# A two-layer trunk kernel: the fourth modulation piece of the gate stage goes to PSUM bank 6 instead of bank 7

### Which function is being tuned?

```python
m = (jax.nn.silu(cond) @ w_mod + b_mod)[:, None, :]      # six pieces of 1024
sh1, sc1, g1, sh2, sc2, g2 = ...
# layer 0, retention heads:
o = o * lax.rsqrt(jnp.mean(o * o, axis=-1, keepdims=True) + EPS)
ret_out = (silu(g) * o.reshape(b, L, RET_V_W))
out = jnp.concatenate([ret_out, gm_out], axis=-1) @ w_out
x = x + g1 * mix
```

### Which lines change?

```diff
@@ -710,7 +710,7 @@   (TensorE's program)
         g_unit(4)
         modulation(*MODS_GATE[2], 7)
         g_unit(5)
-        modulation(*MODS_GATE[3], 7)
+        modulation(*MODS_GATE[3], 6)
         g_unit(6)
         g_unit(7)
@@ -1529,7 +1529,7 @@   (VectorE's program)
         for m in range(8):
             gate(m)
             if m in (4, 5):
-                modulation(*MODS_GATE[m - 2], 7)
+                modulation(*MODS_GATE[m - 2], 11 - m)
```

### Where does the old version spend its time?

The page is one execution under the profiler, slowest core; times in us unless marked ns, Lnnn a source line. Parts: engine busy times, 40 slices in busy tenths (PEclk is TensorE's granted clock), DMA queues, the critical chain, the costliest instruction groups (busy, mean ns, idle before and its releaser), DMA issues.

```text
span 664.6 us, 12270 instructions; the slowest of 8 cores (660.5 to 664.6 us)
## 1 busy us (share of the span) xinstructions
PE 625.1 (94%) x4207; PEld 373.3 (56%) x4207; DVE 369.2 (56%) x782; ACT 312.5 (47%) x563; POOL 45.3 (7%) x87
## 2 busy tenths in 40 slices
PE   0789999999899999999999999999999999999994
PEld 0245644567556655666566666666556566444583
DVE  0374543854735476666996115988857666312134
ACT  0746754466515497776121114333668777411011
POOL 1000011100101000000000000010000000000000
PEclk9999999999989999999999999999999999999998
DMA  8999999826999995693999999899955487640013
GB/s 233 155 169 205 226 178 153 148 103 117 179 166 171 172 167 111 101 167 69 159 170 170 172 172 172 152 167 173 166 109 98 95 126 136 107 77 1 0 63 129
DMA packets 18877, 93.04 MB, mean 140 GB/s; under 512 B 2432, under 2 KB 6912, under 8 KB 9216
## 3 DMA queue, kind: packets, MB, share of 16 engines
q0 software_dynamic: 11088, 78.78, 71.1%
q1 hardware_dynamic: 7728, 13.47, 6.3%
HBM read 164.73 MB, written 6.29 MB: 257 GB/s over the span
## 4 chain that ended last, share of the span: by engine, by line
PE 85%; DMA 7%; DVE 3%; issue 3%; ACT 1%; DVEq 0%; SPq 0%; POOL 0%; ACTq 0%; POOLq 0%
PE ps L725 53%; PE ps L377 16%; PE ps L907 13%; DMA ring<-l_w_mod 5%; DMA xT<-xin 2%; DVE bst L1426 1%; PE ps L457 1%; DVE xT L1669 0%; PE ps L395 0%; PE ps L575 0%; PE ps L475 0%; PE ps L453 0%; ACT sqo L1025 0%; PE ps L542 0%; PE ps L394 0%
## 5 line engine op out<-in xcount | busy, mean ns | idle before, releaser
L725 PE MATMUL ps<-hT,ring 128*128 128x512 bf16 (+1 forms) x1408 | 232.5, 327 | 0.5 <-DVE wbias L1600 0.3
L725 PEld LDWEIGHTS ps<-hT,ring 128*128 128x128 bf16 x1408 | 137.6, 98 | 91.1 <-issue 3.0
L1602 DVE TENSOR_TENSOR tq<-ps,rstd 128x256 f32<-128x256 f32 (+1 forms) x160 | 87.0, 555 | 61.3 <-ACT aT L1204 40.1
L1201 ACT ACTIVATE rl<-tq,wbias 128x256 f32<-128x256 f32 (+1 forms) x128 | 76.4, 606 | 28.0 <-DVE tq L1602 26.8
L725 PE MATMUL ps<-aT,ring 128*128 128x512 bf16 (+1 forms) x512 | 84.2, 326 | 0.0
L907 PE MATMUL ps<-aT,ring 128*128 128x512 bf16 (+1 forms) x512 | 83.9, 326 | 0.0
L1296 DVE SCALAR_TENSOR_TENSOR prod<-ring,scB 128x1024 bf16<-128x1024 bf16 x64 | 76.0, 1217 | 0.0
L1189 ACT ACTIVATE hT<-xT,Amod 128x256 bf16<-128x256 f32 (+1 forms) x48 | 26.8, 605 | 90.9 <-DVE xT L1566 90.9
L907 PEld LDWEIGHTS ps<-aT,ring 128*128 128x128 bf16 x512 | 50.1, 98 | 33.5
L725 PEld LDWEIGHTS ps<-aT,ring 128*128 128x128 bf16 x512 | 49.9, 98 | 32.3
L1566 DVE SCALAR_TENSOR_TENSOR xT<-ps,mod,xT 128x256 f32<-128x256 f32 (+1 forms) x48 | 28.6, 614 | 54.9 <-PE ps L725 53.4
(11 more groups left out here) (150 smaller groups left out, 630.1 us busy)
## 6 DMA issues: line engine op xcount, KB each, us to landing
ring<-l_ffn_w POOLq DMA_DIRECT2D x32, 1024.0 KB, 14.1
ring<-l_w_mod POOLq DMA_DIRECT2D x24, 1024.0 KB, 16.8
ring<-l_w_in POOLq DMA_DIRECT2D x14, 1024.0 KB, 18.6
xT<-xin SPq DMA_DIRECT2D x4, 768.0 KB, 10.2
ns<-Sfp SPq DMA_DIRECT2D x12, 256.0 KB, 2.4
ring<-l_w_out POOLq DMA_DIRECT2D x4, 768.0 KB, 13.0
xo<-xoth SPq DMA_DIRECT2D x2, 1024.0 KB, 19.7
ring<-l_w_out POOLq DMA_DIRECT2D x2, 1024.0 KB, 14.4
```

The costliest lines, as they stand in the source:

```text
L725: inst = pe.matmul(PS[b][:, 0:width], w[:, k, m * 128:(m + 1) * 128], rhs(k), start=(first and k == ks[0]), stop=(last and k == ks[-1]))
L1201: act.activation(rl[:, m % 2, a:b_], tq[m % 3][:, a:b_], AF.Relu, bias=wbias[2 * l][:, m, c:c + 1]).then_inc(*ac.up("relu", l, m, gi))
L1602: dve.tensor_tensor(out[:, a:b_], PS[b][:, 0:b_ - a], rstd[:, a:b_], OP.mult).then_inc(*ve.up(*sig, gi))
```

### How fast was the old version?

| | |
|---|---|
| median of 3 runs | 662.69 us (662.53 to 663.21) |
| profiled execution | 665.61 us |
| span of its slowest core, 7 | 664.6 us (the other cores 660.5 to 664.4) |
| TensorE busy, core 7 | 625.1 us, 94% of the span |
| VectorE, ScalarE, GpSimd busy | 56%, 47%, 7% |
| chain that ended last | TensorE 85%, DMA 7%, VectorE 3% |

### What did the forecast say?

TensorE bounds the kernel, idling before the fourth modulation piece until the third's additions free bank 7. The slowest core falls from 664.6 to 664.1 us; that 0.5 off the 662.69 median gives 662.2 us, range 660.8 to 663.3.

### Faster or slower?

Run time stayed within half a per cent, down by 0.16%.

The changed kernel takes 661.65 us (median of 20 runs, beside 662.52 for 20 runs of the kernel before). This one is 0.9984, 95% interval 0.9977 to 0.9992: faster by about 1.0 us, 0.16%. The forecast of 662.2 had the sign and the mechanism, and too small a gain.

A forecast was written before the change was run, and what follows sets the result against it.

The forecast's parts named there:

- The wait: Gate stage, TensorE before the fourth piece: removing it gains 1.62 us on cores 2, 5, 7, 0.3 to 0.4 on four others.
- The added wait on bank 6: Fourth piece now follows gate 3's read of bank 6, over 1.7 us before g5 ends on core 7; no cost there.
- the data: The fourth piece's weights, issued by GpSimd, had landed 13 us before they are wanted on core 7; no DMA wait.
- VectorE: Gate units 6 and 7: VectorE free at about 186.7 us, last half due at 187.2; half a microsecond left.
- weights: Output projection starting earlier: core 7's new start is only 0.36 us before core 4's, which had no wait for weights.
- The additions of the fourth piece: VectorE behind gate 5: nobody waits for them soon, banks 6 and 7 being reclaimed only deep in the output projection; priced at nothing.
- The half-clock stretch: Core 7, units 6 and 7, TensorE at 1.2 GHz: taken to vanish, worth 1.68 us, raising the gain from 1.62 to 3.30.
- The sum over the cores: Spans in the profiled execution: slowest goes from 664.6 to 664.1 us, core 1 deciding, gain 0.5; mean core gains 1.2.
- rival (c): Another lowered-clock stretch on the deciding core, like core 1's 2.9 us at 478 to 494, makes the kernel slower; chance 0.1.
- rival (a): The slowest core in most executions has the whole wait before the fourth piece; gain 1.4 to 1.8 us, near 661.1; chance 0.3.
- a gain of over 1.3 us: Slowest core's span: a gain above this size was named among the signs that the prediction was wrong.
- (b): Gate stage: something else, such as the tanh chain, replaces the wait, so nothing gained on any core, 662.7 us; chance 0.05.

The follow-up runs named there:

- e1_order: Kernel before, bank 7 kept, with VectorE taking the third piece's additions right behind gate 3 instead of gate 4; ratio to the kernel before 0.9984.
- e8_bank5: Changed kernel with the fourth modulation piece in bank 5, which g6 writes next, instead of bank 6; ratio to the kernel before 1.0038.
- e3: Changed kernel with the second modulation piece in bank 3 instead of bank 2; ratio to the kernel before 0.9976.
- e4: Changed kernel with g7 in banks 6 and 7 instead of 1 and 4; ratio to the kernel before 0.9961.
- e6: Changed kernel with the second piece in bank 3 and g7 in banks 6 and 7; ratio to the kernel before 0.9951.
- e7_change_again: The changed kernel, unaltered, measured once more; ratio to the kernel before 0.9979.
- e9_shifted: Changed kernel with 4 more idle matmuls of ones at the kernel's start; one run, only its profile used, no ratio given.
- e10_both_again: Changed kernel with the second piece in bank 3 and g7 in banks 6 and 7, measured once more; ratio to the kernel before 0.9945.
- e11: Changed kernel with g7 in banks 6 and 7 instead of 1 and 4, measured once more; ratio to the kernel before 0.9959.
- e5_longer_filled: Kernel of e2_longer with 13 unused matmuls of ones filling the wait between g5 and the fourth piece; ratio to the kernel before 1.0028.
- e12_before_again: The kernel before, unaltered, profiled a second time; one run, only its profile used, no ratio given.
- e2_longer: Kernel before with the third piece's additions moved behind gate 5 and both pieces left in bank 7; ratio to the kernel before 1.0052.

### Why was the prediction right, and where it missed?

**The wait.** Right. It was 1.62 us on cores without an early stretch and 0 to 0.4 on the others, set by when VectorE takes the third piece's additions and not by the bank as such (e1_order), and it is gone.

**The added wait on bank 6, the data, VectorE, weights.** Right: no new wait on any core, 0.52 us of slack on VectorE where I worked out half a microsecond, and core 2 starts the output projection at 185.83 without a wait for weights. The additions of the fourth piece, priced at nothing, cost nothing only because bank 6's next writer comes late: in bank 5 they cost a wait of about 2 us (e8_bank5).

**The half-clock stretch.** Right that it goes: over the nine profiles without a wait there (the change, e1, e3, e4, e6, e7, e9, e10, e11), 1 of 72 cores has a late stretch, against 3 of 16 in the kernel before. That one, core 1 of e9_shifted, had a gap of 1.47 us inside the fourth piece, so idleness stood ahead of it too, though core 4 of e10_both_again had the same gap and no stretch. The shorter waits at 163 to 169 us stayed in six of these nine profiles, and they did not keep the late stretch alive. Its price, 1.68 us by my rows, agrees with the 1.8 of the mean core in e5_longer_filled.

**The sum over the cores.** This step failed, in size: "The slowest goes from 664.6 to 664.1, a gain of 0.5 us", and with it "core 1 decides". I read the maximum off one execution, in which core 1, of the kind with little to gain, stood 0.2 us behind core 7. That order seems to come from something else. In that execution six of eight cores had stretches at a granted clock of about 0.81, which none of the other thirteen profiled executions shows, the kernel before in e12_before_again included. The windows of core 1 (65 to 80 us), then of core 7 (65 to 80, 240 to 246, 478 to 494):

```profile
65.00:80.00 15.00, 15.00 (x91) 10.12 (x90) 5.65 (x12) 8.85 (x17) 1.06 (x2) 0.82 0.99 221
...
65.00:80.00 15.00, 14.97 (x99) 10.10 (x98) 6.62 (x13) 9.75 (x19) 1.06 (x2) 0.95 1.01 229
240.00:246.00 6.00, 6.00 (x34) 3.33 (x33) 4.10 (x13) 5.72 (x10) 0.00 (x0) 0.85 1.00 168
478.00:494.00 16.00, 16.00 (x95) 9.55 (x94) 7.76 (x15) 9.66 (x17) 0.53 (x1) 0.92 0.74 129
```

Worked out as in rival (c), core 1 lost 15 x 0.18 + 16 x 0.18 = 5.6 us by them (the second from the earlier trace rows) and core 7 lost 15 x 0.05 + 6 x 0.15 + 16 x 0.08 = 2.9. These are estimates. Without them core 7 would have ended at 661.7 and core 1 at 658.8, far from deciding; next would have been core 3, which had no such stretch, 661.2 and 0.4 us to gain. The same sum then goes from 661.7 to 660.8, a gain of 0.9 us, near the measured 1.0 to 1.4. Rival (c) looked at core 1's second stretch, but only as something that could come on top.

Nor is one order of the cores typical: in the 50 runs of the kernel before that the experiments are compared with, each of the eight cores is the slowest at least twice (core 1 in 16). The slowest core gained 1.4 us (e7_change_again) and the mean core 1.3. My own figure for the mean core was 1.2, and that it came so near is partly luck: it took three of eight cores with the whole wait, two of them with a late stretch, where two profiles have 9 and 3 of 16, and it knew nothing of the gap below. The result lies between the forecast and rival (a). The prediction named a gain of over 1.3 us as a sign that it was wrong; at 1.0 us (0.5 to 1.5), 1.3 (e1_order) and 1.4 (e7_change_again) the gain stands at that edge.

**Rivals.** (a) held in its mechanism as far as two profiles tell: the core that ended last had the whole wait in both (core 7, and core 5 in e12_before_again). Its price of 1.4 to 1.8 us was high, with 1.0 to 1.4 measured. (b) is out by e1_order and e7_change_again. (c) did not happen. The stretch of the earlier trace rows is absent in both new profiles, of the changed kernel and of the kernel before, so it comes and goes by execution and says nothing about the change.

**Not foreseen.** The gap at the instruction stream's place gives part of the gain back, up to 1.08 us on a core of e7_change_again and 0.2 us in the mean of the changed kernel's 16 profiled cores, nearly only on cores that come early.

### What carries over to other kernels?

Where small results pass through a PSUM bank that is claimed again soon, look at what stands ahead of the bank's reader in that engine's order, and give the next user a bank whose reader is long done and whose own next writer comes late. The same reading found two further places here, together worth more than the first (3.5 us in the mean core with all three, 1.3 with the first). When the metric is the slowest of several cores that take turns at it, don't take the order of one execution for the typical one: look first whether some of its cores had stretches of lowered clock that others lacked. Here the mean gain of the cores (1.3 us) was a better guide to that of the slowest (1.4) than the sum over one execution (0.5).

### What did the runs show of the hardware?

A filled wait was about 1.8 us cheaper for the mean core than the same wait left idle. A stretch at 1.2 GHz in the gate stage lasted 3.4 us in every case but one (6.8) and came behind a wait of 1.6 us on 3 of 9 cores, behind 1.7 to 3.0 us on 7 of 8 (e8_bank5), behind 2.8 to 3.6 us on 8 of 8 (e2_longer). Stretches at a granted clock of about 0.81 appeared in one of fourteen profiled executions, there on cores 0 and 1, 4 and 5, 6 and 7, each pair alike, and not on 2 and 3. TensorE stopped for 0.25 to 1.47 us at a fixed place of its instruction stream, on 37 of 80 cores, in ten profiles where nothing ahead had made it wait.
